# One-core diffusion step: the experts' gate and up weights streamed as separate 512-column chunks, with blocks turned four at a time

### Which function is being tuned?

```python
def swiglu(x, w_gu, w_d):                       # w_gu (1024, 2*2816), w_d (2816, 1024)
    g, u = jnp.split(x @ w_gu, 2, axis=-1)
    return (jax.nn.silu(g) * u) @ w_d

def moe_swiglu(x, w_router, w_gu, w_d):
    ...                                          # combine: softmax over the top 2 of 8
    for e in range(N_EXPERTS):
        out = out + combine[:, e:e + 1] * swiglu(t, w_gu[e], w_d[e])
```

### Which lines change?

- A chunk of gate or up holds 512 columns of one of them for half of the rows: gate, gate, up, up for each block of 512 hidden columns. The last 256 columns keep the old form. Five wide blocks and one narrow one replace eleven.
- SiLU and product go over 512 columns at once; gate goes to one PSUM bank, up to another, and neither is doubled any more (for one tile: banks 0 and 1).
- Four blocks are turned into one bank in one visit, two chunks after the up half is done; one ScalarE and one VectorE instruction empty the bank.
- Left-over tokens: two chunks in one visit, after every second chunk; their hidden columns are turned by one instruction (a wide block) or two.
- Of the next expert's gathered rows only the first tile is turned ahead, in two visits of four blocks instead of eight of three; left-over rows are turned when the expert begins.
- The shape with 161 to 192 tokens is dropped (two full tiles instead); no expert here has it.

The core of the diff:

```diff
             if kind == "exp":
+                if j < LAST_BLOCK * 4:
+                    part = j % 4
+                    o = D_FF * (part // 2) + 512 * (j // 4)
+                    return rows(w_moe_gu[0, l, 512 * (part % 2):512 * (part % 2) + 512, o:o + 512], 4)
                 return ffn_src(w_moe_gu[0, l], w_moe_d[0, l], j)
+        GATHER_AT = {4: 0, 6: 1}
+        TURN_AT = {4 * b + 5: b for b in range(LAST_BLOCK)}     # LAST_BLOCK = 5
 # VectorE
+            def expert(T, quarter, e):
...
+                for b in range(LAST_BLOCK + 1):
+                    if b < LAST_BLOCK:
+                        upto(n0 + 4 * b + 4, over)
+                        if b:
+                            lo(b - 1)
+                        upto(n0 + 4 * b + 5, over)
+                        mult(b)
+                    else:
+                        upto(n0 + 4 * b + 3, over)
+                        lo(b - 1)
+                        mult(b)
 # TensorE
-            def gathered(e, kt):
-                for t in range(NT):
-                    ins = pe.transpose(ps[:, 6 + kt % 2, P * t:P * t + P], hx[:, t, P * kt:P * kt + P], ident[:, :])
+            def gathered(e, i):
+                for k in range(4):
+                    kt = 4 * i + k
+                    ins = pe.transpose(ps[:, 6 + i, P * k:P * k + P], hx[:, 0, P * kt:P * kt + P], ident[:, :])
+                def gate_up_chunk(c):
+                    b, part = divmod(c, 4)
...
+                    elif part == 0:
+                        pe.wait_ge(s_sg, GU_B * k + units(b - 1))
+                    elif part == 2:
+                        pe.wait_ge(s_pm, GU_B * k + units(b - 1))
+                    pe.wait_ge(s_lo, NTH[n0 + c] + 1)
+                    hi, lo = halves(n0 + c, 4)
+                    for t in range(T):
+                        for kk in range(4):
+                            kt = 4 * (part % 2) + kk
+                            ins = three(ps[:, t if part < 2 else T + t, :], xhi[:, kt, P * t:P * t + P],
+                                        xlo[:, kt, P * t:P * t + P], hi[:, kk, :], lo[:, kk, :], kt == 0, kt == KT - 1)
+                def between(q):
+                    if quarter and q % 2 == 0:
+                        rest(N_GU + q + 2)
+                        rest(N_GU + q + 3)
+                    if q == 1:
+                        turn(LAST_BLOCK)
+                    if e < NE - 1 and q in GATHER_AT:
...
+                        gathered(e + 1, GATHER_AT[q])
+                more(T, quarter, e)
+                for c in range(N_GU):
+                    ins = gate_up_chunk(c)
+                    if quarter and c == 0:
+                        rest_split(0)
+                        ins = rest_split(1)
+                    pe_done(ins)
+                    if quarter and c % 2 == 0:
+                        rest(c + 2)
+                        rest(c + 3)
+                    if c in TURN_AT:
+                        turn(TURN_AT[c])
```

More of the change, by code:

```diff
@@ L39 @@
 SCALE = HD ** -0.5
[L40 removed]
 QUARTER = P // 4
[L42 removed]
+SHAPES = [(1, 0), (1, 1), (2, 0), (3, 0)]
 CHUNK = 2048
@@ L53 @@
 GU_B = D_FF // 256
+LAST_BLOCK = D_FF // 512
 N_GU, N_WD = 2 * GU_B, FK // 2
@@ L435, in build, with units, ktiles, block_width @@
         N_REST = N_FFN - 2
-        REST_BANK = 3
+        REST_BANK = 1
+        REST_TURN = [5, 5, 5, 5, 2, 3]
+        REST_AT = 512
+        GATHER_AT = {4: 0, 6: 1}
+        TURN_AT = {4 * b + 5: b for b in range(LAST_BLOCK)}
+        def units(b):
+            return min(2 * b + 2, GU_B)
+        def ktiles(b):
+            return 4 if b < LAST_BLOCK else 2
+        def block_width(b):
+            return 512 if b < LAST_BLOCK else 256
+        def gate_done(b):
+            return 4 * b + 1
+        def up_done(b):
+            return 4 * b + 3 if b < LAST_BLOCK else 4 * b + 1
+        def turn_steps(T, b):
+            n = {1: 4, 2: 2, 3: 1}[T]
+            out = []
+            for i in range(0, ktiles(b), n):
+                bank = 6 + b % 2 if T == 1 else 6 + i // n % 2
+                out.append((bank, range(4 * b + i, 4 * b + min(i + n, ktiles(b)))))
+            return out
+        def up_bank(T, t, b):
+            return (T + t, 0) if b < LAST_BLOCK else (t, 256)
+        def gated_part(T, t, b):
+            return gated[:, 0:block_width(b)] if T == 1 else f[:, t, 0:block_width(b)]
+        def rest_width(b):
+            return block_width(b) // 4
+        def gathered_banks(i):
+            return ps[:, 6 + i, :].rearrange("p (k n) -> p k n", k=4)
         class Chain:
@@ L803, in gate_up @@
                     if b:
[L804 to L811, removed]
-                        ins = act.activation(pg[:, t, :], ps[:, 2 * t + b % 2, 0:256], ACT.Silu)
[L813 to L817, removed]
+                        act.wait_ge(s_ht, 2 * b)
+                    for t in range(NT):
+                        ins = act.activation(pg[:, t, :], ps[:, 2 * t + b % 2, 0:256], ACT.Silu)
                     ins.then_inc(s_sg, 1)
@@ L828, in picked, with more @@
                                ).then_inc(s_ghi, 4)
-            def picked_more(kt, w):
-                act.wait_ge(s_more, kt + 1)
-                act.activation(xhi[:, kt, P:P + w], ps[:, 6 + kt % 2, 0:w], ACT.Copy).then_inc(s_morea, 1)
-            def gathered(e, kt):
[L837 to L845, removed]
-                state["n"] = n0 + 2
-                gate_up(T, e + 1, lambda j: n0 + j, n0 + N_GU + 2, half, quarter)
+            def more(T, quarter, e):
+                if T == 1:
+                    return act.sem_inc(s_morea, KT)
+                w = P * (T - 1)
+                for kt in range(KT):
+                    act.wait_ge(s_more, KT * e + kt + 1)
+                    act.activation(xhi[:, kt, P:P + w], ps[:, 6 + kt % 2, 0:w], ACT.Copy).then_inc(s_morea, 1)
@@ new lines, in gathered, with silu, hi @@
+            def gathered(e, i):
+                act.wait_ge(s_ga, KT * e + 4 * i + 4)
+                act.activation(xhi[:, 4 * i:4 * i + 4, 0:P], gathered_banks(i), ACT.Copy).then_inc(s_ghi, 4)
+            def expert(T, quarter, e):
+                n0, k = PLACE["exp", e, 0], e + 1
+                def silu(b):
+                    act.wait_ge(s_pe, n0 + gate_done(b) + 1)
+                    if b:
+                        act.wait_ge(s_ht, FK * k + 4 * b)
+                    elif T > 1 and e:
+                        act.wait_ge(s_yst, 16 * NT * e)
+                    elif T > 1:
+                        act.wait_ge(s_scat, 16 * 2 * NT)
+                    for t in range(T):
+                        ins = act.activation(gated_part(T, t, b), ps[:, t, 0:block_width(b)], ACT.Silu)
+                    if quarter:
+                        w = rest_width(b)
+                        ins = act.activation(gated[:, REST_AT:REST_AT + w], ps[:, 2 + b % 2, 0:w], ACT.Silu)
+                    ins.then_inc(s_sg, units(b) - units(b - 1) if b else 2)
+                def hi(b):
+                    for bank, kts in turn_steps(T, b):
+                        act.wait_ge(s_ht, FK * k + kts.stop)
+                        act.activation(hhi[:, kts.start:kts.stop, 0:P * T],
+                                       ps[:, bank, 0:P * T * len(kts)].rearrange("p (k n) -> p k n", k=len(kts)),
+                                       ACT.Copy).then_inc(s_hhi, len(kts))
+                state["n"] = n0 + 2
+                more(T, quarter, e)
+                for b in range(LAST_BLOCK + 1):
+                    upto(n0 + 4 * b + (4 if b < LAST_BLOCK else 3))
+                    if b:
+                        hi(b - 1)
+                    silu(b)
@@ L1118, in _, with gate_up @@
             dve.wait_ge(s_sil, 1)
-            def gate_up(T, k, at, n1, half=0, middle=None, quarter=0):
-                over = k - 1 if quarter else None
+            def gate_up(at, n1, middle):
                 def lo(b):
                     for i in range(2):
[L1126 to L1135, removed]
-                for b in range(GU_B):
[L1138 to L1147, removed]
@@ L1148, in gate_up @@
+                        dve.wait_ge(s_hhi, 2 * b + i + 1)
+                        dve.tensor_tensor(hlo[:, 2 * b + i, :], ps[:, 6 + i, 0:NT * P], hhi[:, 2 * b + i, :].bitcast(F32),
+                                          ALU.subtract).then_inc(s_hlo, 1)
+                for b in range(GU_B):
+                    upto(at(2 * b + 2))
+                    middle(b)
+                    upto(at(2 * b + 3))
+                    dve.wait_ge(s_sg, b + 1)
+                    for t in range(NT):
                         ins = dve.tensor_tensor(pg[:, t, :], pg[:, t, :], ps[:, 2 * t + b % 2, 256:512], ALU.mult)
-                    if half:
-                        ins = dve.tensor_tensor(pg[0:HALF, 1, :], pg[0:HALF, 1, :], under[0:HALF, 768:1024], ALU.mult)
@@ L1155, in gate_up @@
                         lo(b - 1)
-                upto(n1, over)
+                upto(n1)
```

(177 more changed lines are left out.)

246 lines of the change are left out of this document (133 added, 113 removed).

### What does the profiler show before the change?

How to read it: one execution, slowest core, us unless ns; L and a number is a source line. 1 busy time by engine, 2 the same in 40 slices (tenths; PEclk the granted TensorE clock), 3 DMA queues, 4 the chain that set the end, 5 groups by cost and what they waited for, 6 DMA issues and landing times.

```text
span 1671.6 us, 25256 instructions
## 1 busy us (share of the span) xinstructions
PE 1608.5 (96%) x10330; PEld 1240.5 (74%) x10330; DVE 1067.3 (64%) x1188; ACT 899.3 (54%) x1106; POOL 162.9 (10%) x180
## 2 busy tenths in 40 slices
PE   6999999999999999999999999999999989999994
PEld 3677777777777777777787877878887877767762
DVE  2436663433322655567988889898888856665665
ACT  2435462332222455456777777777777745554553
POOL 2400000000000400003020110202011020001011
PEclk9999999999999999999999999999999999999997
DMA  9972326666573563329999999999999987777771
GB/s 334 331 283 89 98 101 207 223 217 208 202 287 116 158 205 111 95 78 309 375 351 357 376 348 373 346 376 357 357 376 349 384 259 233 238 256 245 242 258 66
DMA packets 296686, 425.08 MB, mean 254 GB/s; under 512 B 21986, under 2 KB 226786, under 8 KB 296448
## 3 DMA queue, kind: packets, MB, share of 16 engines
q1 hardware_dynamic: 282368, 397.99, 70.5%
q0 software_dynamic: 13056, 22.71, 4.5%
q10 hardware_dynamic: 1136, 2.64, 0.4%
HBM read 418.56 MB, written 22.41 MB: 264 GB/s over the span
## 4 chain that ended last, share of the span: by engine, by line
PE 89%; DVE 4%; DMA 4%; issue 1%; ACT 1%; SPq 1%; POOL 0%; DVEq 0%; POOLq 0%; ACTq 0%
PE ps L1506 25%; PE ps L1508 24%; PE ps L1507 24%; PE ps L1895 3%; PE ps L1555 2%; PE ps L1870 2%; DMA raw<-in_w_in_dram 1%; PE ps L1915 1%; DMA raw<-in_w_moe_gu_dram 1%; PE ps L2050 1%; DVE wlo L1014 1%; SPq L493 1%; PE ps L1671 1%; ACT whi L709 1%; PE ps L1702 1%
## 5 line engine op out<-in xcount | busy, mean ns | idle before, releaser
L1014 DVE TENSOR_TENSOR wlo<-raw,whi 128x2048 fp32r<-128x2048 f32 x327 | 747.8, 2292 | 340.7 <-ACT whi L709 227.3
L709 ACT ACTIVATE whi<-raw 128x2048 fp32r<-128x2048 f32 x327 | 626.8, 1919 | 353.9 <-DMA raw<-in_w_ffn_gu_dram 119.8
L1506 PE MATMUL ps<-whi,xhi 128*128 128x512 f32 (+1 forms) x1352 | 544.2, 403 | 7.6 <-issue 2.7
L1508 PE MATMUL ps<-whi,xlo 128*128 128x512 f32 (+1 forms) x1352 | 523.6, 387 | 0.0
L1507 PE MATMUL ps<-wlo,xhi 128*128 128x512 f32 (+1 forms) x1352 | 523.6, 387 | 0.0
L1506 PEld LDWEIGHTS ps<-whi,xhi 128*128 128x128 f32 x1352 | 254.3, 188 | 83.7 <-issue 19.2
L1508 PEld LDWEIGHTS ps<-whi,xlo 128*128 128x128 f32 x1352 | 254.4, 188 | 53.5
L1507 PEld LDWEIGHTS ps<-wlo,xhi 128*128 128x128 f32 x1352 | 255.0, 189 | 45.6 <-issue 0.5
L1506 PE MATMUL ps<-whi,hhi 128*128 128x512 f32 x484 | 198.5, 410 | 2.6 <-DVE wlo L1014 2.6
L1508 PE MATMUL ps<-whi,hlo 128*128 128x512 f32 x484 | 190.5, 394 | 0.0
L1507 PE MATMUL ps<-wlo,hhi 128*128 128x512 f32 x484 | 190.3, 393 | 0.0
(11 more groups left out here) (234 smaller groups left out, 1133.1 us busy)
## 6 DMA issues: line engine op xcount, KB each, us to landing
raw<-in_w_moe_gu_dram SPq DMA_DIRECT2D x352, 512.0 KB
raw<-in_w_moe_d_dram SPq DMA_DIRECT2D x176, 512.0 KB
raw<-in_w_ada_dram SPq DMA_DIRECT2D x96, 512.0 KB
raw<-in_w_in_dram SPq DMA_DIRECT2D x44, 512.0 KB
raw<-in_w_ffn_gu_dram SPq DMA_DIRECT2D x44, 512.0 KB
raw<-in_w_ffn_d_dram SPq DMA_DIRECT2D x22, 512.0 KB
raw<-in_w_out_dram SPq DMA_DIRECT2D x16, 512.0 KB
bias<-rpb_rows POOLq DMA_DIRECT2D x32, 96.0 KB, 5.1
```

The source lines that it names most:

```text
L709: act.activation(whi[m % SPL][:, :], raw[n % RING][:, :], ACT.Copy).then_inc(s_hi, 1)
L1014: dve.tensor_tensor(wlo[n % RING][:, :], raw[n % RING][:, :], whi[NTH[n] % SPL][:, :].bitcast(F32), ALU.subtract).then_inc(s_lo, 1)
L1506: pe.matmul(out, a_hi, w_hi, start=start, stop=False)
L1508: return pe.matmul(out, a_lo, w_hi, start=False, stop=stop)
```

### What were the times without the change?

| | before |
|---|---|
| time, median of 3 runs | 1667.14 us (1666.4 to 1667.16) |
| the profiled execution: time, span | 1673.29 us, 1671.6 us |
| mean granted TensorE clock | 0.989 |
| TensorE busy | 1608.5 us (96%), 10330 matmul instructions |
| VectorE / ScalarE busy | 1067.3 us (64%) / 899.3 us (54%) |
| turned blocks of the experts (L1870), 128x128 | 176 in 700 to 1660 us |
| turned left-over blocks (L1876), 32x32 | 176 in 700 to 1660 us |
| turned gathered rows (L2050), 128x128 | 168 in 700 to 1660 us |
| matmuls of left-over tokens, gate and up (L1895) / down (L1915) | 1536 / 352 records |
| transfers of 760 to 1350 us | 213.56 MB, 362 GB/s on average |

### What was expected?

TensorE was taken to set the pace in the experts: 14 us saved in six without left-over tokens plus 22 us in two with them, 1667 - 36 = 1631 us; predicted 1632 us, between 1614 and 1655 us.

### Did it help?

The kernel now needs 3.1% less time.

| | after | before |
|---|---|---|
| time, median of 5 runs each | 1613.93 us (1611.23 to 1618.33) | 1666.42 us (1665.23 to 1667.16) |
| the profiled execution: time, span | 1618.33 us, 1616.6 us | as shown above |
| six experts without left-over tokens, start to start | 566.3 us | 587.7 us |
| of each: gate and up (mean of 6) / down (mean of the first 5) | 62.4 / 31.3 us | 64.5 / 33.2 us |
| gate and up of the two experts with left-over tokens | 91.9 and 89.7 us | 103.9 and 106.2 us |

The ratio of after to before is 0.9687, with a 95% interval from 0.9668 to 0.9706: the kernel became 3.1% faster, by 52.5 us. The stage times are read from the timeline of TensorE in the two profiled executions, whose spans differ by 55.0 us: a stage begins with its first matmul of 512 columns, and the last one ends with its last.

A forecast was written before the change was run, and what follows sets the result against it.

The forecast's parts named there:

- the turn visit holds the stream up by about 0.4 us: Experts without left-over tokens: each turn visit delays TensorE about 0.4 us; eleven become six longer ones, 1.3 us less an expert.
- The stream: Weights come barely in time; the change needs slightly faster delivery; if it holds back the first six experts, 1645 us.
- Row blocks: Experts without left-over tokens: eight visits with 24 turned row blocks become two with eight, about 1.1 us less each.
- Turned left-over columns: Experts with left-over tokens: eleven turns of 0.97 us become five of about 0.8 us and a short one, 6 us less.
- Paired visits: Experts with left-over tokens: pairing saves about 0.15 us for each of 16 pairs, 2.5 us.
- The start of these experts: Experts with left-over tokens: a shorter start and fewer row blocks save some 2 us for each expert.
- The way to slower: One bank each for gate and up: up chunks stall 1.2 us in 48 blocks, 58 us, 1689 us; slower 0.09.

### Why was the prediction right on the side and the range, and where its steps failed?

The forecast was 1632 us, between 1614 and 1655; measured were 1613.9 us, on the lower edge. It had said that TensorE sets the pace, that its matmuls stay, and that what surrounds them shrinks by 36 us. Of the 54.3 us found in the stages, the two experts with left-over tokens gave 32.9 us and the six without gave 21.4 us; the forecast had 22 and 14. **The main cause of the outcome is, in the two experts with left-over tokens, that TensorE meets the small pieces of these tokens in fewer and larger groups among its full matmuls, and so changes between the two less often (left-over products of two chunks at a time, left-over columns turned by one instruction: 20.9 us of the 32.9), and, in the other six, that the weight rows are 2 KB instead of 1 KB: they alone gave 11.7 us, and without them the whole rest of the change gave 0.9 us of the 21.4.**

**Step that failed: "the turn visit holds the stream up by about 0.4 us", so fewer turn visits save 1.3 us an expert.** (In a turn visit TensorE leaves its stream of 512-column matmuls to transpose finished blocks of 128 x 128.) Fewer visits saved 0.2 us an expert at most: with the old kernel and 2 KB rows alone, gate and up took 62.6 us with all eleven turn visits, against 62.4 us after the whole change and 64.5 us before it. In an expert without left-over tokens, two chunks and a turn took 5.70 us early in gate and up and 6.10 us later, with the same instructions. The prediction read the later period, 0.63 us more than the 5.47 us of its matmuls, and put 0.4 us of this down to the visit. Turned blocks cost 0.11 us each on TensorE, alone or four at a time, and there are 22 before and after: two of them are nearly all of the 0.23 us that the early period has beside its matmuls. The other 0.4 us of the later one were the stream of weights: 1 MB chunks of 1 KB rows came at about 349 GB/s, and TensorE wanted 2.10 MB in 5.70 us, 368 GB/s. That the six experts gained all the same, and more than forecast, was luck: the longer rows, for which the sum had no term, paid for what the visits did not.

**The stream was named, but only as a condition.** The prediction said that the change needs a stream a little faster than before and that rows of 2 KB should not make that harder. This was right, and stronger than it was put. Four kernels give the six experts from start to start:

| | all blocks as before | the change's blocks and visits |
|---|---|---|
| rows of 1 KB | 587.7 us | 586.8 us |
| rows of 2 KB | 576.0 us | 566.3 us |

With the rows put back to 1 KB, nearly all of the gain in these experts (20.5 of 21.4 us) was gone: the down chunks kept their 31.3 us, but gate and up went to 66.0 us, so that a whole expert took 97.8 us, as before the change: the stream set its time. The 10 us that fewer row blocks give came only on a faster stream. The Trainium skill, "DMA: Bandwidth & Descriptors", section Specifications, puts the smallest transfer for line rate at 512 B; the runs here differ from it: rows of 1 KB stayed at 348 GB/s, and rows of 2 KB reached 388 GB/s with TensorE as the limit, so the measurement decides.

**Row blocks: right, and mis-sized.** Forecast 1.1 us an expert for turning 8 instead of 24 gathered row blocks of the next expert during the down chunks, measured 1.95 us (33.2 to 31.3 us). Spreading the eight blocks over eight visits cost 0.2 us, so it is the 16 missing blocks, 1.8 us at 0.11 us each, not the visits.

**Turned left-over columns: the mechanism right, the size too small.** The forecast let the turn of 512 columns, left-over columns included, fall from 2 x 0.97 to about 0.8 us; it fell to 0.61 us, 13.3 us over ten blocks instead of the 12 forecast for all turns of both experts, the short ones included. Putting eight small pieces back among the turned blocks brought the turn to 1.93 us again and cost 14.9 us; the same pieces in one group cost 6.6 us. What comes with the changes of form is the larger half. This agrees with the Trainium skill, "TensorEngine Tiling (Array Packing)", section Key Properties: a change of tiling mode drains TensorE. No run shows the drain itself; the price of one more change there and back was about 0.27 us.

**Paired visits (the left-over products of two chunks done in one visit): the mechanism right, the size less than half.** Forecast 0.15 us a pair; a pair of chunks fell from 2 x 3.96 to 7.54 us, 0.38 us or 7.6 us over the 20 pairs in gate and up of the two experts, and doing these pairs apart again cost 0.36 us each.

**The start of these experts: forecast some 2 us an expert together with the fewer row blocks.** Of the 28.5 us that gate and up of the two experts with left-over tokens became shorter, 13.3 us are turns and 7.6 us pairs; the other 7.6 us lie at the start, 6.0 of them in the last expert. The chain of waits before has TensorE's left-over matmuls there in small groups with gaps:

```profile
1500.50 2.03 PE ps L1895 x55
1502.53 0.32 issue
1502.85 0.44 PE ps L1895 x6
1503.28 0.31 issue
1503.59 0.48 PE ps L1895 x5
```

and after in one run:

```profile
1462.84 5.45 PE ps L2105 x192
```

What made the gaps stays open; no run took them alone. Part of it may be no effect of the change: in the run with only the row length changed, the last expert's gate and up took 101.8 us instead of 106.2.

In the first of the two the profiled execution after lost time at the start. TensorE stood idle for 3.13 us before it turned the left-over rows of this expert, a step that the change puts at its start. From 1325 to 1331 us the granted clock was then 0.50, the lower of its two levels (1.2 of 2.4 GHz), and the twelve full matmuls of the first chunk stood 0.43 us apart instead of 0.23, some 2.4 us in all. With the row blocks turned one at a time the idle time at this place was 1.96 us, the clock stayed at 1.00, and this gate and up took 89.8 us instead of 91.9.

The 4.5 us that down of the two experts became shorter were not taken apart.

**The way to slower did not come.** An up chunk waiting 1.2 us in each of 48 blocks for the product before it was given as 1689 us. After, the period of four chunks is 11.36 us: 48 matmuls at 0.227 us are 10.90, four turned blocks at 0.11 us are 0.44, so there is no room for such a wait.

### What carries over to other kernels?

Read the same step early and late in a phase: where it grows with the same instructions, look for a limit upstream before you take the difference for the price of what stands nearest in the timeline. Here, removing work from an engine that shares the limit with a stream paid only once the stream was faster too (0.9 us without, 9.7 us with); try each half alone. On TensorE count changes between full and small tiles, not visits, and group the small ones.

### What was not expected of the hardware?

A turned block of 128 x 128 float32 between full matmuls costs 0.11 us of the stream, though its record says 0.27 us alone, and a visit adds next to nothing to it. Weights in rows of 1 KB came at 348 to 350 GB/s over long stretches, while those in rows of 2 KB reached 381 to 388 GB/s in the same place of the kernel. Before and after, the granted TensorE clock in the six experts without left-over tokens was 1.00, so the clock has no part in their gain.
